# Two transformer blocks on one core: a weight unit behind each norm split on GpSimd, the root's row by transposes, and a modulation step moved behind a norm

### What is the reference?

```python
def rms_norm(x, g):
    x32 = x.astype(jnp.float32)
    y = x32 * lax.rsqrt(jnp.mean(x32 * x32, axis=-1, keepdims=True) + EPS)
    return (y * g.astype(jnp.float32)).astype(x.dtype)
...
    x = x + mixed @ w_out[l]
    x = x + peer_ffn(rms_norm(x, norm2_g[l]), w_peer_q[l], ...)
...
    mod = silu_c @ ada_w[layer] + ada_b[layer]
    shift_m, scale_m, gate_m, shift_f, scale_f, gate_f = jnp.split(mod, 6, axis=-1)
```

### What does the change do?

The second of the three units that `first_tiles` takes becomes a "G" unit: its low half is made by GpSimd. The row of the norm is written by two transposes instead of two matmuls against the identity. At the experts' norm ("n2") one modulation step of VectorE, which ran ahead of the last sums of squares, runs behind the norm.

```diff
             def row(name, ids=range(8), idle=0):
...
                 for tt in range(2):
-                    last = mm(P[:, tt * 128:tt * 128 + 128], rstd[:, tt:tt + 1].to_broadcast([128, 128]), ident, start=True, stop=True)
+                    last = tp(P[:, tt * 128:tt * 128 + 128], rstd[:, tt:tt + 1].to_broadcast([128, 128]), ident)
...
             def first_tiles(one, two, x, need, ids=range(8)):
 
                 P, Q = take(one[0], ids), take(two[0], ids)
-                u = [(o, *unit((key, half, 0), w, c + half, 0, 1024, 128)) for (key, w, c), half, o in
-                     ((one, 0, P[:, 0:256]), (one, 1, P[:, 256:512]), (two, 0, Q[:, 0:256]))]
+                u = []
+                for (key, w, c), half, o, W.kinds in ((one, 0, P[:, 0:256], "V"), (one, 1, P[:, 256:512], "G"), (two, 0, Q[:, 0:256], "V")):
+                    u.append((o, *unit((key, half, 0), w, c + half, 0, 1024, 128)))
                 keep(P, 4)
...
                     beside_units(key, 8)
                 else:
                     lows(W.at[key, 0, 0] + 1 + AHEAD)
-                    next(mo, None)
                 sums("n2", sqo, i)
...
             norm("n2", xT, lambda k: pc("norm2", k), hbuf, XA)
+            next(mo, None)
```

### What did one profiled run look like?

One profiled execution on the slowest core, in us unless ns is written; L12 is line 12 of the kernel. 1 busy time (PEld: TensorE's weight loads), 2 busy tenths in 40 slices (PEclk: granted clock), 3 DMA queues, 4 the chain that ended last, 5 costly groups with the idle time before them and its releaser, 6 DMA issues.

```text
span 2053.1 us, 39743 instructions
## 1 busy us (share of the span) xinstructions
PE 1996.7 (97%) x16490; PEld 1944.6 (95%) x16490; DVE 1576.0 (77%) x2806; ACT 1121.1 (55%) x1743; POOL 280.8 (14%) x265
## 2 busy tenths in 40 slices
PE   7999998999999999999999999999999999999998
PEld 7899988999999999999999999998889999999998
DVE  6888689785999777787777788664668887877764
ACT  5578678545444666654444455474445554445553
POOL 0000000002888544430000000000100000000000
PEclk9999999999999999999999999999999999999999
DMA  5444433657555343446766777433025677655553
GB/s 198 167 156 139 159 127 119 212 200 258 186 187 186 138 143 139 142 147 224 266 237 239 274 265 256 154 135 143 17 69 214 248 244 272 216 184 173 185 179 121
DMA packets 104435, 375.53 MB, mean 183 GB/s; under 512 B 11584, under 2 KB 12096, under 8 KB 103872
## 3 DMA queue, kind: packets, MB, share of 16 engines
q1 hardware_dynamic: 104256, 372.99, 52.1%
HBM read 370.84 MB, written 2.10 MB: 182 GB/s over the span
## 4 chain that ended last, share of the span: by engine, by line
PE 73%; DVE 19%; ACT 3%; issue 2%; DMA 2%; SPq 0%; POOLq 0%; POOL 0%; DVEq 0%; ACTq 0%
PE ps L377 20%; PE ps L378 20%; PE ps L379 20%; DVE wl L1562 3%; PE ps L784 3%; DVE arenap L1939 3%; ACT wh L1110 1%; DMA raw<-in_ada 1%; PE ps L463 1%; DVE arenap L1904 1%; PE ps L464 1%; PE ps L465 1%; DVE arenap L1899 1%; DVE arenap L1902 1%; DVE arena L1674 1%
## 5 line engine op out<-in xcount | busy, mean ns | idle before, releaser
L377 PE MATMUL ps<-xah,wh 128*128 128x256 f32 x2800 | 797.9, 285 | 6.6 <-DVE wl L1562 5.9
L378 PE MATMUL ps<-xal,wh 128*128 128x256 f32 x2800 | 787.4, 281 | 0.0
L379 PE MATMUL ps<-xah,wl 128*128 128x256 f32 x2800 | 787.1, 281 | 0.0
L1110 ACT ACTIVATE wh<-raw 128x1024 fp32r<-128x1024 f32 (+1 forms) x608 | 622.2, 1037 | 292.3 <-PE ps L379 140.7
L1562 DVE TENSOR_TENSOR wl<-raw,wh 128x1024 fp32r<-128x1024 f32 (+2 forms) x539 | 638.3, 1204 | 171.5 <-ACT wh L1110 170.3
L377 PEld LDWEIGHTS ps<-xah,wh 128*128 128x128 f32 x2800 | 528.3, 189 | 20.0 <-issue 9.8
L378 PEld LDWEIGHTS ps<-xal,wh 128*128 128x128 f32 x2800 | 528.5, 189 | 0.5 <-issue 0.2
L379 PEld LDWEIGHTS ps<-xah,wl 128*128 128x128 f32 x2800 | 528.4, 189 | 0.0
L2317 POOL TENSOR_TENSOR wl<-raw,wh 128x1024 fp32r<-128x1024 f32 (+1 forms) x69 | 163.1, 2370 | 1136.3 <-ACT wh L1110 1136.2
L377 PE MATMUL ps<-hh,wh 128*128 128x256 f32 x1024 | 289.5, 283 | 5.8 <-DVE wl L1562 5.8
L378 PE MATMUL ps<-arenar,wh 128*128 128x256 f32 x1024 | 287.7, 281 | 0.0
(11 more groups left out here) (353 smaller groups left out, 2959.6 us busy)
## 6 DMA issues: line engine op xcount, KB each, us to landing
raw<-in_pu SPq DMA_DIRECT2D x128, 512.0 KB, 3.3
raw<-in_pv SPq DMA_DIRECT2D x128, 512.0 KB, 3.7
raw<-in_ada SPq DMA_DIRECT2D x96, 512.0 KB, 4.3
raw<-in_ff_up SPq DMA_DIRECT2D x88, 512.0 KB, 4.3
raw<-in_w_xbc SPq DMA_DIRECT2D x32, 512.0 KB, 3.2
raw<-in_ff_down SPq DMA_DIRECT2D x32, 512.0 KB, 4.0
raw<-in_w_z SPq DMA_DIRECT2D x16, 512.0 KB, 3.2
raw<-in_w_so SPq DMA_DIRECT2D x16, 512.0 KB, 4.5
```

The lines of the kernel that those rows point to most:

```text
L377: mm(o, w0, x0, start=start, stop=False, skip_group_check=skip)
L378: mm(o, w0, x1, start=False, stop=False, skip_group_check=skip)
L379: return mm(o, w1, x0, start=False, stop=stop, skip_group_check=skip)
L1110: put(W.hi(i), W.raw(i), ACT.Copy).then_inc(S["high"], 1)
```

### How long did it take before?

| what | value |
|---|---|
| time, median of 3 | 2060.24 us (2059.74 to 2060.33) |
| span of the profiled execution | 2053.1 us |
| TensorE busy | 1996.7 us, 97% |
| VectorE busy | 1576.0 us, 77% |
| ScalarE busy | 1121.1 us, 55% |
| GpSimd busy | 280.8 us, 14% |
| shares of the chain that ended last | PE 73%, DVE 19%, ACT 3% |

### What was predicted before the run?

TensorE, busy 97% of the span, was taken to bound the kernel, idling behind each norm's serial chain. The terms 2.2 + 0.8 - 1.5 + 1.0 + 2.6 made 5.1 us faster: 2055.2 us, range 2052.0 to 2059.0.

### What happened to the run time?

The kernel needs nearly the same time, 0.42% more.

The changed kernel takes 2067.51 us (median of 6 runs, 2063.66 to 2068.99) against 2059.15 us for the kernel before (median of 6 runs, 2053.87 to 2060.33). The ratio is 1.0042, with a 95% interval of 1.0033 to 1.0052: about 8.6 us slower, where 5.1 us faster was forecast.

What follows compares the result with a forecast made beforehand.

Steps and rivals of the forecast that it cites:

- The held slot: At the experts' norm: the step's weight slot frees near 455, delaying a queued load; 1.5 us given back for waiting.
- The 2.2 us of the step: At the experts' norm: moving the modulation step behind the norm removes its time ahead of the sums, about 2.2 us saved.
- The 0.8 us for the second unit's subtraction: At the experts' norm: the subtraction leaves VectorE between the last two residuals; 0.8 us saved, ScalarE's conversion being next.
- GpSimd is free and starts early enough: At the subtraction moved to GpSimd: it takes 2.37 us instead of 1.22, but no loss was counted.
- The 1 us at the first feed-forward norm: At the first feed-forward norm (1548.53): the same subtraction leaves the chain, about 1 us saved.
- The transposes: At the norm's row: two transposes replace matmuls, 0.33 us at eight norms, 2.6 us saved, a little more at lower clock.
- The forecast's strongest way to be slower: Held slot delays the in-order weight queue 7 us, TensorE waits, GpSimd late at several norms: 2065 us; slower, chance 0.08.

### Why was the prediction wrong?

The forecast was 5.1 us faster, and 8.6 us slower was measured. The main cause is the moved modulation step. Moved alone, it made the kernel 7.8 us slower (ratio 1.0038, 1.0021 to 1.0054), and in the profile TensorE waits 8.66 us, once, right behind the row of the experts' norm, for a PSUM bank: one of eight pieces of the memory into which it adds up its products.

- **The bank was missed.** The forecast counted the step as two multiplications and a chunk's closing on VectorE, 2.2 us to be saved, and asked only which weight slot it would hold. But the closing reads the chunk's sums out of a PSUM bank, and the banks go round: the norm's first tiles, the products that start as the scaled slices come, get that very bank. As long as the step ran ahead of the norm, the bank was free at 444.9. Behind the norm it is free at 459.0, while the tiles are wanted at 450.3. This is the step of the forecast that failed. With the tiles put on other banks the 8.7 us wait was gone, and the loss fell from 8.6 to 5.6 us.
- **The held slot was seen and sized too small.** The forecast gave back 1.5 us for the weight load that queues behind the step's slot. With the bank out of the way TensorE waited 4.7 us for that weight, and the kernel was still 5.6 us slower than before. The forecast had the slot free near 455 and the unit ready 1.5 us behind its need at 460.6, so near 462. In that run the multiplications ended at 457.6, the load went out at 458.5 together with the loads and the store that had queued up, the weight was not rounded before 465.8, and TensorE could start on it at 468.3. It would have wanted it at 463.6, and not at 460.6: what TensorE takes up near 460.6 is the unit before, which was in by then. So the need was three microseconds later than counted and the weight six. In the changed kernel the longer wait for the bank covered this one. Only with both undone, other banks and the multiplications back ahead of the sums, was the loss down to nothing that could be measured (ratio 1.0003, 0.9993 to 1.0012); with the whole step back in its place, which also undoes both, 2.3 us were left (1.0002 to 1.0021).
- **The 2.2 us of the step were real, but GpSimd took them back.** With the step moved alone, TensorE's idle 1.80 us ahead of the mean were gone, and the row of the norm started 2.5 us earlier, counted from the two residuals ahead of the chain. In the changed kernel it is only 0.5 us earlier: 1.73 us of the idle time are there again, because the sum that now follows takes 2.87 us instead of 0.68 while GpSimd subtracts.
- **The 0.8 us for the second unit's subtraction at the same norm came to 0.2.** From the first of the last two residuals to the reciprocal it took 3.32 us before and 3.11 us after. ScalarE's rounding of the third unit, which the forecast saw next in line, took nearly the whole gain.
- **"GpSimd is free and starts early enough" asked the wrong question.** It is, and in the changed kernel TensorE never waits for the units that it makes behind the norms. But a VectorE operation with both tensor operands in SBUF (the memory that both engines work on) that was issued while GpSimd subtracted was held until GpSimd was nearly or quite done: the sum above, and two multiplications, 3.65 us instead of 1.53. GpSimd's units alone made the kernel 3.1 us slower (ratio 1.0015, 1.0005 to 1.0025): 2.1 us more idle time at the experts' norm, and a new wait of 1.2 us for the reciprocal ahead of the short convolution, a norm for which the forecast had counted nothing.
- **The 1 us at the first feed-forward norm did not come.** VectorE lost the subtraction between the two last residuals there, as forecast, but ScalarE still rounded the third unit (1.04 us) between their squares. The last square ended 0.3 us earlier after the first of the two residuals, but the mean behind it then ran at a granted clock of 0.50 and took 1.01 us, where it had run at 1.00 and taken 0.61. From that residual to the reciprocal it took 3.45 us before and 3.58 us after. ScalarE was the next in line, which the forecast had allowed for at one norm and forgotten at the other.
- **The transposes were right.** Forecast: 2.6 us, a little more where the clock was low. Measured alone: 3.3 us (ratio 0.9984, 0.9975 to 0.9993); at full clock the row takes 0.43 us instead of 0.71.

The forecast's strongest way to be slower, a queue held for 7 us and GpSimd late, named the right step and the right direction, with a chance of 8%. That its 2065 us lie near the measured 2067.5 is luck: the bank was not in it, the slot's delay was hidden behind the bank, and GpSimd's units came in time.

What stays open: it is not shown that the parts simply add. The step alone (7.8 us), GpSimd alone (3.1) and the transposes alone (-3.3) sum to 7.6 us, near the 8.6 measured and within the intervals, yet GpSimd holds another operation at the experts' norm once the step has moved. Which part of GpSimd's 3.1 us is waiting and which the lower clock behind the waits, and the other norms' small shifts, were not taken apart further. A kernel with the transposes, the bank and the slot right and no unit on GpSimd was not tried.

### What carries over to other kernels?

Before a step is moved, list all that it releases, not only the time it takes: PSUM banks, weight slots, places in an in-order queue; and look up who takes each of them next. When two releases are late, the longer wait hides the shorter, so undoing one shows only the difference. An idle engine is no free place for work if operations of the engine that is being relieved stretch while it runs, as the sum did here from 0.68 to 2.87 us: look in the trace of the kernel before for such operations.

### What did the runs show of the hardware?

In these traces a VectorE operation with both tensor operands in SBUF, issued while GpSimd was subtracting two SBUF tensors, was not slowed in part; it ended nearly as if it had started when GpSimd was done. The sum that takes 0.68 us alone started at 443.09 in the changed kernel and ended at 445.96, 0.55 us behind GpSimd's end at 445.41. Operations with one operand in PSUM kept their time: the two residuals of the first feed-forward norm ran inside GpSimd's 2.38 us and took 0.87 us together, as such a pair takes in the kernel before (1545.71), where GpSimd is idle at that norm. Two tensor operands are not the only case: in the kernel before a TENSOR_SCALAR on one 128x512 tensor in SBUF, started at 1458.81, 0.07 us behind a subtraction of GpSimd, took 2.60 us instead of 0.49. The trace of the kernel before had shown the hold on two operands already, where GpSimd made a unit of the experts:

```profile
495.77 2.40 POOL L2317 TENSOR_TENSOR wl<-raw,wh 128x1024 fp32r<-128x1024 f32 x1 [495.35 <-ACT wh L1110]
...
496.20 0.69 DVE L1650 TENSOR_REDUCE modc<-ps 128x4 f32<-128x512 f32 x1 [3.56 <-PE ps L566]
...
496.93 1.26 DVE L1655 TENSOR_TENSOR modc<-modc,pcol 128x4 f32<-128x4 f32 x1
```

The reduction out of PSUM takes its usual 0.69 us; the small sum of two SBUF tensors, 0.16 us elsewhere, takes 1.26 us and ends with GpSimd, at 498.19 against 498.17.

The Trainium skill, "GPSIMD Engine Reference", Key points, says that GpSimd shares its SBUF interfaces with VectorE and that instructions with two SBUF inputs contend. The trace agrees (2.87 us for 0.68).
